# Eight-core decoder block: same-buffer transfers left unordered, casts and head finishing rescheduled

**Profiler page.** One profiled execution on the slowest core, in us unless ns is written; L12 is line 12 of the kernel. 1 busy time (PEld: TensorE's weight loads), 2 busy tenths in 40 slices (PEclk: granted clock), 3 DMA queues, 4 the chain that ended last, 5 costly groups with the idle time before them and its releaser, 6 DMA issues.

```text
span 1952.5 us, 33513 instructions; the slowest of 8 cores (1930.3 to 1952.5 us)
## 1 busy us (share of the span) xinstructions
PE 1617.7 (83%) x12112; PEld 984.4 (50%) x12112; DVE 609.7 (31%) x1171; ACT 971.3 (50%) x1379; POOL 152.6 (8%) x196
## 2 busy tenths in 40 slices
PE   2788888878794879997899987886495899999999
PEld 1344444437574767775576655553142444444444
DVE  1455454441412121112212233433241505133130
ACT  2566656648794869886587745552020403021120
POOL 1100000000000120001110121012120000000000
PEclk9899999999897989999999999998797899999999
DMA  6333333328577552112131232233554111120102
GB/s 182 122 109 118 99 98 98 98 41 150 147 159 146 87 114 44 34 50 87 61 109 66 98 119 87 76 109 124 172 179 147 52 65 65 44 87 22 65 1 76
DMA packets 78048, 185.87 MB, mean 95 GB/s; under 512 B 39792, under 2 KB 40304, under 8 KB 73712
## 3 DMA queue, kind: packets, MB, share of 16 engines
q1 hardware_dynamic: 75184, 162.53, 26.2%
q0 software_dynamic: 2704, 21.20, 6.9%
HBM read 178.70 MB, written 47.32 MB: 116 GB/s over the span
## 4 chain that ended last, share of the span: by engine, by line
PE 56%; DMA 15%; ACT 11%; DVE 7%; issue 6%; POOL 3%; SPq 1%; DVEq 0%; ACTq 0%; POOLq 0%
PE psum L173 56%; ACT arena L173 11%; DVE arena L173 7%; DMA w_b<-w 4%; POOL arena L173 3%; DMA arena<-w_b 3%; DMA arena<-w_qkv 2%; DMA x1s<-arena 2%; DMA arena<-w_gc 1%; DMA arena<-hsp 1%; DMA arena<-wub 1%; DMA arena<-w_uc 1%; DMA arena<-x1s 1%; SPq L173 1%; DVEq L163 0%
## 5 line engine op out<-in xcount | busy, mean ns | idle before, releaser
L173 PE MATMUL psum<-arena 128*128 128x512 bf16 (+3 forms) x12112 | 1617.7, 294 | 330.9 <-DVE arena L173 222.9
L173 PEld LDWEIGHTS psum<-arena 128*128 128x128 bf16 x12112 | 984.4, 100 | 963.8 <-issue 448.3
L173 ACT ACTIVATE arena<-psum,arena 128x1024 bf16<-128x1024 f32 (+4 forms) x704 | 636.5, 956 | 366.0 <-PE psum L173 337.5
L173 ACT ACTIVATE arena<-psum 128x512 f32<-128x512 f32 (+1 forms) x288 | 170.4, 593 | 461.9 <-PE psum L173 404.4
L173 DVE SCALAR_TENSOR_TENSOR arena<-psum,arena 128x512 bf16<-128x512 f32 (+1 forms) x240 | 168.8, 710 | 268.9 <-ACT arena L173 201.7
L173 ACT ACTIVATE arena<-arena 128x1 f32<-128x1 f32 (+3 forms) x303 | 166.3, 558 | 88.2 <-DMA arena<-x1s 35.2
L173 POOL TENSOR_TENSOR arena<-arena 128x512 bf16<-128x512 f32 (+7 forms) x108 | 112.3, 1040 | 961.8 <-DVE arena L173 957.2
L173 DVE COPY arena<-psum 128x1024 bf16<-128x1024 bf16 (+5 forms) x166 | 100.2, 603 | 222.4 <-PE psum L173 218.7
L173 DVE SCALAR_TENSOR_TENSOR arena<-arena 128x128 f32<-128x128 f32 (+4 forms) x226 | 97.4, 432 | 110.6 <-POOL arena L173 91.3
L173 DVE TENSOR_SCALAR arena<-arena 128x128 f32<-128x128 f32 (+4 forms) x189 | 81.2, 429 | 143.7 <-ACT arena L173 127.5
L173 DVE SCALAR_TENSOR_TENSOR arena<-arena,psum 128x512 f32<-128x512 f32 x64 | 43.4, 686 | 160.4 <-PE psum L173 138.3
(11 more groups left out here) (11 smaller groups left out, 17.2 us busy)
## 6 DMA issues: line engine op xcount, KB each, us to landing
arena<-xkv SPq DMA_DIRECT2D x64, 512.0 KB, 3.9
arena<-wch SPq DMA_DIRECT2D x32, 768.0 KB, 4.9
w_b<-w POOLq DMA_DIRECT2D x32, 512.0 KB, 6.1
arena<-w_b SPq DMA_DIRECT2D x32, 512.0 KB, 4.6
arena<-x1s SPq DMA_DIRECT2D x32, 512.0 KB, 4.0
arena<-w_gc SPq DMA_DIRECT2D x8, 1024.0 KB, 9.6
arena<-xkv SPq DMA_DIRECT2D x32, 256.0 KB, 3.0
arena<-wob SPq DMA_DIRECT2D x8, 1024.0 KB, 5.2
```

The source lines that it names most:

```text
L173: return lambda e: getattr(e, name)(*a, **k)
```

**Starting point.**

| | before |
|---|---|
| median of 3 runs (lowest to highest) | 1954.13 us (1949.9 to 1959.1) |
| profiled execution, time / span of its slowest core | 1954.12 us / 1952.5 us |
| spans of the eight cores | 1930.3 to 1952.5 us |
| TensorE (PE) busy | 1617.7 us, 83% |
| ScalarE (ACT) busy | 971.3 us, 50% |
| VectorE (DVE) busy | 609.7 us, 31% |
| GpSimd (POOL) busy | 152.6 us, 8% |

**Computes.**

```python
h = rmsnorm(x, norm1_g)
u, q, k, v, gl = split(h @ w_in)
ya = causal_multiscale_pool(u, pool_w, pool_scale) @ w_branch_a   # 4 groups, windows 2, 4, 8, 16
q, k = rmsnorm(q, q_norm_g), rmsnorm(k, k_norm_g)                 # 4 heads x 2 x 64
yb = differential_attention(q, k, v, lam, subln_g) @ w_branch_b   # causal, ALiBi
g = sigmoid(gl + gate_b)
x = x + (g[:, :, 0] * ya + g[:, :, 1] * yb) @ w_out
x = x + square(relu(rmsnorm(x, norm2_g) @ w_ff1)) @ w_ff2
```

**Modification.**

- `Prog.emit`: a DMA that writes a token whose last writer is a DMA of the same stream, with no reader since, no longer waits for that writer. This holds for the two halves of a weight load, the four blocks of `load_hT`, the four pieces of `load_w`, and all casts into one DRAM tensor.
- 25 of the 41 casts are issued in the projections (two per group from group 2 on), the other 16 every 8 tiles in attention; they no longer read the last V token.
- `ones_cols` goes from GpSimd to VectorE.
- The fold has two buffers, and its multiplications come 20 tiles behind the load, one per tile, in place of four at once 10 tiles behind.
- `fin1`, the finishing of a head, is split into `fin1` to `fin1e` at consecutive tiles; the inverse root of the first four heads runs on ScalarE (Ln, Exp) in place of VectorE and GpSimd.
- The subtraction that makes the pooled product's input moves from `grp_u` into a `pre` of `grp_pm`; in strip 3 `grp_pm` first lets 12 turns of `pump` pass. `F4` orders its groups differently.
- Four residual buffers (`o_xr`) in place of two.
- The loads of `w_2` behind attention are spread over the drain, and those of its second half are issued in the first feed-forward strip.

```diff
         for t in writes:
-            if t.w is not None:
+            if t.w is not None and not (is_dma and t.w.stream == sname and not t.r):
                 deps.append(t.w)
...
-            return [v_piece(r) for r in range(4)] + [k_piece(h) for h in range(4)] + [q_piece]
+            def cast_piece(fn):
+                def piece():
+                    fn()
+                    if early and g >= 2:
+                        early.pop(0)()
+                return piece
+
+            ps = [v_piece(r) for r in range(4)] + [k_piece(h) for h in range(4)] + [q_piece]
+            ps[4] = cast_piece(ps[4])
+            ps[8] = cast_piece(ps[8])
+            return ps
...
             vv = view(KV0 + g * GB + 4096, [16, VS], BF16)
-            P.emit("pool", I("memset", vv[:, :, 128:129], 1.0), writes=[t_V[g]])
+            P.emit("dve", I("memset", vv[:, :, 128:129], 1.0), writes=[t_V[g]])
...
                                for i in range(2)])
+        t_pcab = Tok("pcab"); t_pco = Tok("pco"); t_pcp = Tok("pcp"); t_pc1 = Tok("pc1"); t_pc2 = Tok("pc2")
+        precasts = []
+
+        def precast(dst, src, tok, stream):
+            precasts.append(lambda: P.emit("pool", I("dma_start", out=dst, in_=src), writes=[tok], stream=stream))
+
+        precast(wpb, pool_w, t_pcp, "pcp")
+        for r in range(0, 1024, 256):
+            precast(wch[r:r + 256, 2048:3072], w_abc[r:r + 256, :], t_pcab, "pcab")
+        for r in range(0, 256, 64):
+            precast(wob[r:r + 64, :], w_oc[r:r + 64, :], t_pco, "pco")
+        for r in range(0, 512, 32):
+            precast(w1_b[r:r + 32, :], w_1[r:r + 32, :], t_pc1, "pc1")
+        early = list(precasts)
+        precasts.clear()
+        for r in range(0, 512, 32):
+            precast(w2_b[r:r + 32, :], w_2[r:r + 32, :], t_pc2, "pc2")
+
         for g in range(NG):
...
         o_merged = R[3] + 24576
-        o_xr = [Q0 + 12288, Q0 + 14336]
+        o_xr = [Q0 + 12288, Q0 + 14336, T0 + 63488, T0 + 65536]
...
-            precasts.append(lambda: P.emit("pool", I("dma_start", out=dst, in_=src), reads=[t_V[NG - 1]], writes=[tok], stream=stream))
...
-        o_fs = T0 + 16384; o_fo = T0 + 32768
-        fsv = view(o_fs, [2048], F32); fov = view(o_fo, [2048], BF16)
-        t_fs = M.tok(o_fs, 8192, "fs"); t_fo = M.tok(o_fo, 4096, "fo")
+        o_fs = [T0 + 16384, T0 + 24576]; o_fo = [T0 + 32768, T0 + 36864]
+        fsv = [view(o, [2048], F32) for o in o_fs]; fov = [view(o, [2048], BF16) for o in o_fo]
+        t_fs = [M.tok(o, 8192, "fs") for o in o_fs]; t_fo = [M.tok(o, 4096, "fo") for o in o_fo]
         t_wub = Tok("wub"); t_wch = [Tok(f"wch{i}") for i in range(8)]
...
             src = w_uc[:, n * 2048:(n + 1) * 2048] if n < 2 else w_gc[(n - 2) * 128:(n - 1) * 128, :]
-            P.emit("sync", I("dma_start", out=fsv, in_=src), writes=[t_fs], stream="fst")
-
-        def fold_mul(n):
+            P.emit("sync", I("dma_start", out=fsv[n % 2], in_=src), writes=[t_fs[n % 2]], stream=f"fst{n % 2}")
+
+        def fold_mul(n, q):
+            k = n % 2
             nk = 4 if n < 2 else 8
...
             step = nk // 4
-            for q in range(4):
-                gc = small[:, 28 + k0 + q * step:28 + k0 + (q + 1) * step].unsqueeze(2).broadcast_to([128, step, w_])
-                sl = slice(q * 512, (q + 1) * 512)
-                P.emit("dve", I("tensor_tensor", out=fov[:, sl].rearrange("p (k c) -> p k c", c=w_),
-                                in0=fsv[:, sl].rearrange("p (k c) -> p k c", c=w_), in1=gc, op=ALU.mult),
-                       reads=[t_fs, t_g1c], writes=[t_fo])
-            if n < 2:
-                P.emit("sync", I("dma_start", out=wub[:, n * 2048:(n + 1) * 2048], in_=fov), reads=[t_fo], writes=[t_wub], stream="fwr")
-            else:
-                P.emit("sync", I("dma_start", out=wch[(n - 2) * 128:(n - 1) * 128, 0:2048], in_=fov),
-                       reads=[t_fo], writes=[t_wch[n - 2]], stream="fwr")
+            gc = small[:, 28 + k0 + q * step:28 + k0 + (q + 1) * step].unsqueeze(2).broadcast_to([128, step, w_])
+            sl = slice(q * 512, (q + 1) * 512)
+            P.emit("dve", I("tensor_tensor", out=fov[k][:, sl].rearrange("p (k c) -> p k c", c=w_),
+                            in0=fsv[k][:, sl].rearrange("p (k c) -> p k c", c=w_), in1=gc, op=ALU.mult),
+                   reads=[t_fs[k], t_g1c], writes=[t_fo[k]])
+            if q == 3:
+                if n < 2:
+                    P.emit("sync", I("dma_start", out=wub[:, n * 2048:(n + 1) * 2048], in_=fov[k]), reads=[t_fo[k]], writes=[t_wub], stream=f"fwr{k}")
+                else:
+                    P.emit("sync", I("dma_start", out=wch[(n - 2) * 128:(n - 1) * 128, 0:2048], in_=fov[k]),
+                           reads=[t_fo[k]], writes=[t_wch[n - 2]], stream=f"fwr{k}")
...
                            reads=[tcur, T["corr"]], writes=[tcur])
-                pj = n % 2
-                P.emit("dve", I("scalar_tensor_tensor", out=pooled_[pj].rearrange("p (b t) -> p b t", t=128), in0=cur[:, :, 16:144],
-                                scalar=1.0 / POOL_W[g], in1=uT[:, :, 16:144], op0=ALU.mult, op1=ALU.subtract),
-                       reads=[tcur, t_uT], writes=[t_s[pj]])
                 if after:
...
             st = {}
-            pj = (g + 1) % 2
+            nadd = g + 1
+            cj, pj = (nadd - 1) % 2, nadd % 2
+
+            def pre():
+                P.emit("dve", I("scalar_tensor_tensor", out=pooled_[pj].rearrange("p (b t) -> p b t", t=128), in0=sb_[cj][:, :, 16:144],
+                                scalar=1.0 / POOL_W[g], in1=uT[:, :, 16:144], op0=ALU.mult, op1=ALU.subtract),
+                       reads=[T[f"s{cj}"], T["uT"]], writes=[T[f"s{pj}"]])
...
                                 op0=ALU.mult), reads=[tb[st["b"]], t_small], writes=[t])
-            return G([f], fin)
+            return G([f], fin, pre=pre)
...
             s, hf, blk = outq[n]
-            k = n % 2
+            k = n % 4
             t = lazy(f"xr{k}", o_xr[k], 2048)
...
                 assert outq[n] == (s, hf, blk)
-                k = n % 2
+                k = n % 4
                 P.emit("dve", I("scalar_tensor_tensor", out=xr[k], in0=bank(st["b"]), scalar=0.5, in1=xr[k], op0=ALU.mult, op1=ALU.add),
...
                     ring_next()
-                load_xr(n + 2)
+                load_xr(n + 4)
                 if after:
...
-            return [us[0], o[(0, 0)], o[(0, 1)], grp_pm(0), us[1], o[(0, 2)], o[(0, 3)], grp_pm(1), us[2], o[(1, 0)], o[(1, 1)],
-                    grp_pm(2), us[3], o[(1, 2)], o[(1, 3)], grp_pm(3)]
+            oo_ = [o[(hf, b)] for hf in range(2) for b in range(4)]
+            return ([us[0], oo_[0], grp_pm(0), us[1]] + oo_[1:3] + [grp_pm(1), us[2]] + oo_[3:5] + [grp_pm(2), us[3]] + oo_[5:8] + [grp_pm(3)])
...
                         return
+                    if fq[0].get("rest", 0) > 0:
+                        fq[0]["rest"] -= 1
+                        return
                     cur_g[0] = fq.pop(0)
                     cur_g[1] = 0
+                    if cur_g[0]["pre"]:
+                        cur_g[0]["pre"]()
+                        return
                 g = cur_g[0]
...
                        reads=[tb[b_]], writes=[t_Oev])
+
+        def fin1b(idx):
             k = idx % 2
...
                                 scalar2=None, op0=ALU.mult), reads=[t_Oev, t_rz], writes=[t_t])
+
+        def fin1c(idx):
+            k = idx % 2
+            rz = small[:, 56 + 8 * k:64 + 8 * k].rearrange("p (i c) -> p i c", c=2)
             for i in range(4):
...
                                 in1=tmp[:, i, :], op0=ALU.mult, op1=ALU.add), reads=[t_Oev, t_rz, t_t], writes=[t_o])
+
+        def fin1d(idx):
             for i in range(4):
...
                        reads=[t_o], writes=[t_t, t_ssq])
+
+        def fin1e(idx):
             rs = small[:, 80:84]
-            P.emit("dve", I("tensor_scalar", out=rs, in0=small[:, 72:76], scalar1=1.0 / 128, scalar2=EPS, op0=ALU.mult, op1=ALU.add),
-                   reads=[t_ssq], writes=[t_rs])
-            P.emit("pool", I("tensor_tensor", out=rs, in0=rs, in1=mhalf, op=ALU.pow), reads=[t_rs, t_small], writes=[t_rs])
+            if idx < 4:
+                P.emit("act", I("activation", out=rs, in_=small[:, 72:76], func=AF.Ln, scale=1.0 / 128, bias=EPS),
+                       reads=[t_ssq], writes=[t_rs])
+                P.emit("act", I("activation", out=rs, in_=rs, func=AF.Exp, scale=-0.5), reads=[t_rs], writes=[t_rs])
+            else:
+                P.emit("dve", I("tensor_scalar", out=rs, in0=small[:, 72:76], scalar1=1.0 / 128, scalar2=EPS, op0=ALU.mult, op1=ALU.add),
+                       reads=[t_ssq], writes=[t_rs])
+                P.emit("pool", I("tensor_tensor", out=rs, in0=rs, in1=mhalf, op=ALU.pow), reads=[t_rs, t_small], writes=[t_rs])
...
                 at(starts[idx] + 3, lambda idx=idx: make_qz(idx + 1, *order[idx + 1]))
-                at(e + 5, lambda idx=idx: fin2(idx))
```

(59 more changed lines are left out.)

**Outcome.** Slower: a run takes 0.53% more time than it did.

The changed kernel takes 1964.62 us (median of 9 runs; before 1956.9 us, median of 9). The ratio to before is 1.0053, with a 95% interval of 1.0034 to 1.0072: slower by half a per cent, where a gain of over 5% was forecast. Two large movements cancel: attention starts at 592.52 us in place of 443.63 us, and what lies between there and the feed-forward layer takes 138 us less (938.1 us after, 1075.9 us before).

The account below looks back on a forecast made before the run. TensorE, busy 1617.7 of 1952.5 us, was taken as the path, held by engines and queues working in order; savings of 15 + 30 + 35 + 25 = 105 us gave 1848 us, between 1812 and 1890 with 8 chances in 10.

Parts of the forecast that it names:

- What is added is small: Added work: a few ScalarE operations for four heads, and cast traffic under the projections that could delay loads of x.
- The way to the other side: Projections: casts delay every group's loads some 8 us over 14 groups, late gaps only change cause; near 1970 us; slower 0.02.
- the sum: All savings on TensorE's path: 15 + 30 + 35 + 25 = 105 us.
- start and projections: At the start, VectorE's memset is free and halves of a load no longer wait for each other: about 15 us less.
- the stalls of strip 3: Attention, strip 3: later, deeper fold buffers, unordered casts and root on ScalarE remove about 30 of 33.7 us.
- short waits: Rest of TensorE's waits for VectorE, about 149 us: split finishing, timely pooled product, parallel strip loads remove a sixth, 25 us.
- drain: Around the drain, unordered, spread weight pieces and four residual buffers take 35 of 40 us off waits of 13.99 and 25.98 us.

**Why the prediction was wrong.**

**The main cause.** The change loses its gain because all 41 casting DMAs, which GpSimd issues, run off in one burst at the start of the projections. The prediction had 1848 us, the kernel takes 1964.62. With the order among the casts put back and nothing else touched, it takes 1795.83 us (before, on the same chip, 1951.07), and attention starts at 424.53 us in place of 592.52. Behind that point the kernel takes the same with that order and without it, 1369.8 and 1370.3 us: the burst costs 168 us, all of it in the projections, and hides a gain of about 155.

**The step that failed** is the sentence "What is added is small", which counted the casts under the projections as light traffic. It took the place where an instruction is emitted, two casts per group, for the time at which it is issued. A place in the program holds an instruction back only if it waits for something or its engine is busy. The change took both waits from the casts, the one for the last V token and the one for the cast before, and GpSimd had nothing else to do: the 41 casts left between 46.5 and 67.6 us. The profile of before had shown what held them, 179.6 us of GpSimd's idle time ended by its own previous cast. The prediction counted that wait as a loss to be saved; it was also what kept the number of casts in flight small.

**The way to the other side** that the prediction named was close: casts that delay the loads of x, ending near 1970 us. Its size came close by luck, for it had the form wrong: 8 us in each of 14 groups, where it is one stall of 153.78 us early in the projections, and it took the later gaps to stay, where 138 us of them went. With a chance of 0.02 for slower it was hardly weighed at all. Casts held to the program's pace (1802.4 and 1818.17 us) or to one after another (1795.83 us) cause no such stall, so it is not the traffic but the depth of the burst.

**The gains were real, and larger than the sum.** With the casts chained, the span is 158.2 us shorter than before (1952.5 less 1794.3), against 105 forecast:

| stretch | forecast | measured |
|---|---|---|
| start and projections (first matmul of attention: 443.63, now 424.53 us) | 15 | 19.1 |
| attention (to the last head's copies: 924.8, now 807.0 us) | 30 for the stalls of strip 3, and 25 for short waits, some of them outside attention | 117.8 |
| drain (from there to the feed-forward layer: 151.2, now 130.6 us) | 35 | 20.6 |

The start was right: VectorE's memset is free of GpSimd, and the halves of the weight loads run side by side; with all transfers ordered again attention starts 13 us later. The 33.7 us of stalls in strip 3 (the first strip, waits of 9.72, 5.48 and 18.54 us) went as forecast. The other waits of TensorE for VectorE in attention were mis-sized: all of them together fell from 141.0 to 56.1 us, so behind the stalls another 51.2 us went, twice the 25. These are the two sums, before and with the casts chained (total, times, longest):

```profile
PE psum L173 <- DVE arena L173: 141.0, 76, 18.5
PE psum L173 <- DVE arena L173: 56.1, 67, 8.8
```

The drain gave less than the 35 us, which the prediction took from its two longest waits. These fell by 27.7 us, 25.98 and 13.99 us to 9.22 and 3.08. But a short wait between them grew: the one for VectorE ahead of a group of 128x128 matmuls was 1.13 us and is 8.65 with the casts chained. Its row before:

```profile
1421.03 7.52 PE L173 MATMUL psum<-arena 128*128 128x128 bf16 x40 [1.13 <-DVE arena L173]
```

With all transfers ordered the drain takes 149.5 us, so nearly all of its 20.6 us come from loads that no longer wait for each other.

**The term that was missing** is the clock. The prediction took waits off and left the matmuls at their old pace. With fewer waits the granted clock rose from 0.937 to 0.973 of full speed on average, and the same 12112 matmuls took 35.9 us less, 33.0 of them in attention, where the clock rose from 0.94 to 0.99. TensorE was busy 1617.7 us before; this is its row with the casts chained, on a core whose records are complete (span 1793.7 us; stretch, then its busy time and matmuls first):

```profile
0.00:1795.00 1795.00, 1581.82 (x12112) 968.16 (x12112) 611.58 (x1183) 971.62 (x1387) 148.10 (x176) 0.97 0.37 104
```

The clock was low where TensorE waited: in the stretch from 600 to 640 us of the kernel before, which holds the stall of 18.54 us, it was 0.74; in the changed kernel from 50 to 250 us, where TensorE was busy for only 35.4 us, it was 0.60. What the waits themselves gave is then 122.9 us of idle time (334.8 less 211.9), 18 above the sum of 105. Of the short waits in strips 2 to 0, TensorE's waiting for VectorE fell from 76.8 to 43.7 us, 20.6 us of it by the split of a head's finishing (64.3 us with the pieces put back together). Unordered loads are worth 26 us in attention (833.0 us with all transfers ordered, 807.0 with only the casts ordered), but most of that is not a gain over the kernel before: with all transfers ordered the changed kernel waits 23.3 us for the loads of one weight (`wub`), where the kernel before waited 4.9 us.

**What stays open.** How many casts may be in flight before the loads of x suffer was not tried: between a new one about every 8 us and 41 at once lies the whole range. The one run between, 24 at once, had them at the start of attention and lost some 58 us (1854.16 us). Why the packets of the casts take longer in the burst is open too. Nor were the fold's second buffer, the move of the pooled subtraction and the four residual buffers taken apart.

**What to carry to other kernels.**

Before an ordering wait is removed, ask what else it does: in a queue whose engine is otherwise idle it may be the only thing that limits how much is in flight. The place in the program where a DMA is emitted is no schedule; to spread transfers, make each wait for something that happens at the time meant, or for the one before it. And a burst has no fixed price: here 41 casts cost 168 us beside the loads of the projections, and 24 of them cost 58 us at the start of attention, where they held up the loads that VectorE needed first. Look for the transfers that must pass it.

**What the runs showed of the hardware.**

In a burst the software queue and the hardware queue were served the same number of packets (330 and 329 in 50 us, and 319 and 319 with larger packets of the spill), though a data packet of the one had some 32 KB and one of the other 256 bytes; a 512 KB load of x behind a spill of 1024 such packets took up to 183.7 us, where 3.9 us is the median before. The packets of the same casts also took more time of the DMA engines in the burst than one after another: 9.9% of 1962.8 us, or 194 us of all 16 engines, against 7.7% of 1794.3 us, or 138 us. From 50 to 250 us of the burst the 16 engines were fully busy (a share of 1.00) and moved 117 GB/s; with the casts chained, from 50 to 345 us, they moved 171 GB/s at a share of 0.82. Even the issue of loads slowed: three loads of x, whose issue takes 0.33 us elsewhere, held SyncE for 7.7, 19.3 and 19.3 us.
